# Splitting the last expert's down projection by output columns

### What does this kernel compute?

```python
def rmsnorm(x, g):
    x32 = x.astype(jnp.float32)
    y = x32 * lax.rsqrt(jnp.mean(x32 * x32, axis=-1, keepdims=True) + EPS)
    return (y * g.astype(jnp.float32)).astype(x.dtype)

def moe(x, w_router, b_router, w_gate, b_gate, w_up, b_up, w_down, b_down):
    ...
    for e in range(N_EXPERTS):
        g = jnp.minimum(xf @ w_gate[e] + b_gate[e], SWIGLU_LIMIT)
        u = jnp.clip(xf @ w_up[e] + b_up[e], -SWIGLU_LIMIT, SWIGLU_LIMIT)
        hdn = (u + 1.0) * (g * jax.nn.sigmoid(SWIGLU_ALPHA * g))
        out = out + combine[:, e:e + 1] * (hdn @ w_down[e] + b_down[e]).astype(jnp.float32)
    return out.astype(x.dtype).reshape(bsz, t, d)

# in layer():   y = h + moe(rmsnorm(h, g_ffn), ...)
# in reference(): y_prompt = rmsnorm(hp, g_final); y_sample = rmsnorm(hs, g_final)
```

### What does the change do?

The last expert's down weights are loaded by output columns (columns 0 to 511 of all 1024 rows in one slot, 512 to 1023 in the other), where before they were loaded by rows. The projection of the left columns is completed first, into one PSUM bank, that of the right into another. The left columns are copied, spread, added and squared apart from the right ones, and the two sums of squares are added. VectorE makes one of the copies of the right columns. The third tile's 32 rows are spread as two matmuls of 512 columns, where before they were four of 256 side by side. The filler matmuls ahead of the last chunk are gone, and one small square root stands ahead of the last expert's copies on ScalarE.

```diff
--- before.py
+++ after.py
@@ -306,6 +306,9 @@
         s_y = sem("piece_output_in_sbuf")
         s_sc = sem("output_spread_to_tokens")
         s_add = sem("output_added")
+        s_yb = sem("last_right_columns_in_sbuf")
+        s_sca = sem("last_left_columns_spread")
+        s_adda = sem("last_left_columns_added")
         s_sum = sem("output_complete")
         s_fin = sem("final_rows_ready")
         s_end = sem("results_stored")
@@ -497,12 +500,14 @@
                         load(e, gu_chunk(e, q), slot_of(gu_chunk(EARLY + 2, q)), "gu", q)
                     for q in range(2):
                         load(e - 1, d_chunk(e - 1, q), slot_of(d_chunk(EARLY + 1, q)), "d", q)
-                load(E - 1, d_chunk(E - 1, 0), slot_of(d_chunk(E - 1, 0)), "d", 0)
-                m = d_chunk(E - 1, 1)
-                sp.wait_ge(used, m - SLOTS + 1)
-                for h, here in enumerate((landed[slot_of(m)], s_last)):
-                    sp.dma_start(slot_half(MIX_CHUNKS + m, h),
-                                 w_down[E - 1, 1, :, h * HALF:(h + 1) * HALF]).then_inc(here, 16)
+                w_last = A["w_down"][0][E - 1].rearrange("(q p k) n -> q p k n", q=2, k=KQ)
+                for c in range(2):
+                    m = d_chunk(E - 1, c)
+                    sp.wait_ge(used, m - SLOTS + 1)
+                    for q in range(2):
+                        here = s_last if c + q == 2 else landed[slot_of(m)]
+                        sp.dma_start(slot_half(MIX_CHUNKS + m, q).rearrange("p (k n) -> p k n", k=KQ),
+                                     w_last[q, :, :, c * 512:(c + 1) * 512]).then_inc(here, 16)
 
 
                 def load_piece(e, n, r):
@@ -814,7 +819,17 @@
                 selection(E // 2 - 1)
                 turned(E - 1, 1)
                 output(E - 2, 0, d_chunk(E - 2, 1))
-                output(E - 1, 1, d_chunk(E - 1, 1), BK_X)
+                def last_output(c, halves, done):
+
+                    act.wait_ge(used, d_chunk(E - 1, c) + 1)
+                    for h in halves:
+                        ins = act.copy(y_e[CAP:2 * CAP, c * 512 + h * 256:c * 512 + (h + 1) * 256],
+                                       ps[h * CAP:(h + 1) * CAP, (BK_X, BK_D)[c], 0:256])
+                    ins.then_inc(done, 1)
+
+                act.activation(stat[:, 8 * TILES - 1:], ones[:, 0:1], ACT.Sqrt)
+                last_output(0, (0, 1), s_y)
+                last_output(1, (0,), s_yb)
 
                 def piece(e, n, r):
                     sigmoid(E + n)
@@ -822,12 +837,32 @@
                     turned(E + n, 0)
                     output(E + n, 0, N_CHUNKS + 6 * n + 5)
 
-                for i in range(TILES):
-                    act.wait_ge(s_add, TILES * (E // 2 - 1) + i + 1)
-                    square(i, h_tok[:, i, :], 0)
-                    if i:
-                        root(i - 1, 2 * TILES + i, 3)
-                root(TILES - 1, 3 * TILES, 3)
+                def last_square(i, c):
+
+                    if c == 0:
+                        act.wait_ge(s_adda, i + 1)
+                    else:
+                        act.wait_ge(s_add, TILES * (E // 2 - 1) + i + 1)
+                    at = (12, 0)[c] + i
+                    ins = act.activation(h_tok[:, i, c * 512:(c + 1) * 512], acc[:, i, c * 512:(c + 1) * 512], ACT.Square,
+                                         accum_out=stat[:, at:at + 1])
+                    if c == 1:
+                        ins.then_inc(s_sq, 1)
+
+                def last_root(i):
+
+                    act.wait_ge(s_ms, 2 * TILES + i + 1)
+                    act.activation(stat[:, 6 + i:7 + i], stat[:, 3 + i:4 + i], ACT.Sqrt, scale=1.0 / D).then_inc(s_root, 1)
+
+                last_square(0, 0)
+                last_square(1, 0)
+                last_square(0, 1)
+                last_square(1, 1)
+                last_root(0)
+                last_square(2, 0)
+                last_root(1)
+                last_square(2, 1)
+                last_root(2)
 
                 def norm_again():
                     act.wait_ge(s_sum, 1)
@@ -1272,21 +1307,59 @@
                 turn_hidden(E - 1)
                 down_chunk(0, 1, slots[1], fills[1])
                 slots, fills = ring_place(d_chunk, E - 1, 2, None)
-                down_bias(E - 1, 1, BK_X)
-                down_chunk(1, 0, slots[0], fills[0], BK_X)
+                last_ps = (BK_X, BK_D)
+
+                def last_down(c, q):
+
+                    w = ring[:, slots[c], q * HALF:(q + 1) * HALF].rearrange("p (k n) -> p k n", k=KQ)
+                    for k in range(KQ):
+                        for h in range(2):
+                            ins = nc.tensor.matmul(ps[h * CAP:(h + 1) * CAP, last_ps[c], 0:256], hid_t[:, 1, k, q, :],
+                                                   w[:, k, h * 256:(h + 1) * 256], start=False, stop=(q == 1 and k == KQ - 1))
+                    return ins
+
+                def last_bias(c):
+
+                    for h in range(2):
+                        at = c * 512 + h * 256
+                        nc.tensor.matmul(ps[h * CAP:(h + 1) * CAP, last_ps[c], 0:256], pick[:, 1, 1, :],
+                                         bias[:, 2, at:at + 256], start=True, stop=False)
+
+                def last_spread(i, c):
+
+                    n = min(P, T - i * P)
+                    ins = nc.tensor.matmul(ps[0:n, OUT_BANKS[i] + c, :], sel_t[:, i * P:i * P + n],
+                                           y_e[:, c * 512:(c + 1) * 512], start=True, stop=True)
+                    ins.then_inc((s_sca, s_sc)[c], 1)
+
+                pe.wait_ge(s_hts, E)
+                pe.wait_ge(s_pickd, E)
+                pe.wait_ge(s_xe, E)
+                last_bias(0)
+                pe.wait_ge(landed[slots[0]], fills[0])
+                for q in range(2):
+                    ins = last_down(0, q)
+                ins.then_inc(used, 1)
+                pe.wait_ge(s_y, E - 1)
+                last_bias(1)
+                pe.wait_ge(landed[slots[1]], fills[1] - 16)
+                last_down(1, 0)
+                pe.wait_ge(s_last, 16)
+                last_down(1, 1).then_inc(used, 1)
+
                 pe.wait_ge(s_gc, E)
                 pe.wait_ge(s_uc, E)
-                keep_warm(ps[:, BK_GU, :], 8)
-                last_rows = [ring[:, slots[1], t * D:(t + 1) * D] for t in range(4)]
-                pe.wait_ge(landed[slots[1]], fills[1] - 16)
-                down_rows(1, 4, last_rows[0:2], BK_X)
-                pe.wait_ge(s_last, 16)
-                down_rows(1, 6, last_rows[2:4], BK_X).then_inc(used, 1)
-
                 pe.wait_ge(s_add, TILES * (E // 2 - 1))
                 pe.wait_ge(s_hts, E)
-                for i in range(TILES):
-                    spread_tile(E - 1, E // 2 - 1, i, bk=OUT_BANKS[i])
+                pe.wait_ge(s_sts, E // 2)
+                pe.wait_ge(s_y, E)
+                last_spread(0, 0)
+                last_spread(1, 0)
+                pe.wait_ge(s_yb, 2)
+                last_spread(0, 1)
+                last_spread(1, 1)
+                last_spread(2, 0)
+                last_spread(2, 1)
 
                 def piece(e, n, r):
                     k, g = E + n, E // 2 + n
@@ -1703,11 +1776,34 @@
                 hidden(E - 1)
                 select_weighted(E - 1, 1, E // 2 - 1, rank)
 
-                add_tile(E // 2 - 1, 0, OUT_BANKS[0])
-                add_tile(E // 2 - 1, 1, OUT_BANKS[1])
-                mean_square(0, 2 * TILES + 1, 0)
-                add_tile(E // 2 - 1, 2, OUT_BANKS[2])
-                mean_square(1, 2 * TILES + 2, 0)
+                def last_add(i, c):
+
+                    g = E // 2 - 1
+                    if c == 0:
+                        dve.wait_ge(s_sca, i + 1)
+                    else:
+                        dve.wait_ge(s_sc, TILES * g + i + 1)
+                    dve.wait_ge(s_add, TILES * g)
+                    n = min(P, T - i * P)
+                    a = acc[0:n, i, c * 512:(c + 1) * 512]
+                    V.tensor_tensor(a, ps[0:n, OUT_BANKS[i] + c, :], a, ALU.add).then_inc((s_adda, s_add)[c], 1)
+
+                def last_mean(i):
+
+                    dve.wait_ge(s_sq, 2 * TILES + i + 1)
+                    V.tensor_scalar(stat[:, 3 + i:4 + i], stat[:, i:i + 1], stat[:, 12 + i:13 + i], D * EPS, ALU.add,
+                                    ALU.add).then_inc(s_ms, 1)
+
+                dve.wait_ge(used, d_chunk(E - 1, 1) + 1)
+                V.tensor_copy(y_e[CAP:2 * CAP, 768:1024], ps[CAP:2 * CAP, BK_D, 0:256]).then_inc(s_yb, 1)
+                last_add(0, 0)
+                last_add(1, 0)
+                last_add(0, 1)
+                last_add(1, 1)
+                last_mean(0)
+                last_add(2, 0)
+                last_add(2, 1)
+                last_mean(1)
 
                 def next_ranks(r):
                     dve.wait_ge(s_cnt, r)
@@ -1738,7 +1834,7 @@
 
                 dve.wait_ge(s_gfin, 16)
```

(2 more changed lines are left out.)

### What did one profiled run look like?

How to read it: one execution, slowest core, us unless ns; L and a number is a source line. 1 busy time by engine, 2 the same in 40 slices (tenths; PEclk the granted TensorE clock), 3 DMA queues, 4 the chain that set the end, 5 groups by cost and what they waited for, 6 DMA issues and landing times.

```text
span 1211.8 us, 15696 instructions
## 1 busy us (share of the span) xinstructions
PE 1114.9 (92%) x5815; PEld 510.7 (42%) x5816; DVE 425.3 (35%) x1011; ACT 161.8 (13%) x317; POOL 90.6 (7%) x124
## 2 busy tenths in 40 slices
PE   7999999999999989899998989898989898989895
PEld 5777777663433323233323232323333333333332
DVE  2899997542221212122221212121212222222122
ACT  3211146230101000000000000001010000000002
POOL 3555210120000000000000000000000000000000
PEclk8999999999999999999999999999999999999998
DMA  9983422569999999999999999999999999999993
GB/s 277 309 265 137 159 97 104 209 225 391 422 421 422 420 422 421 422 421 421 421 422 422 421 422 421 423 422 422 422 422 421 422 422 422 422 422 422 421 422 138
DMA packets 84689, 440.39 MB, mean 363 GB/s; under 512 B 7974, under 2 KB 30758, under 8 KB 35738
## 3 DMA queue, kind: packets, MB, share of 16 engines
q1 hardware_dynamic: 83482, 437.08, 89.2%
q0 software_dynamic: 1024, 2.77, 0.8%
q10 hardware_dynamic: 144, 0.00, 0.0%
HBM read 438.24 MB, written 2.43 MB: 364 GB/s over the span
## 4 chain that ended last, share of the span: by engine, by line
PE 69%; DMA 28%; DVE 1%; issue 1%; SPq 1%; ACT 1%; DVEq 0%
PE ps L1094 26%; DMA ring<-in_w_gate 25%; PE ps L886 13%; PE ps L1154 11%; PE ps L1184 5%; PE ps L1073 3%; PE ps L965 3%; PE ps L988 2%; DMA ring<-in_w_down 2%; PE ps L854 2%; DMA ring<-in_w_in 1%; PE ps L1086 1%; PE ps L956 1%; PE ps L1188 1%; PE ps L1075 1%
## 5 line engine op out<-in xcount | busy, mean ns | idle before, releaser
L1094 PE MATMUL ps<-ring,ws 128*64 128x512 f32 x2032 | 459.6, 596 | 50.3 <-DMA ring<-in_w_up 27.3
L1094 PEld LDWEIGHTS ps<-ring,ws 128*64 128x64 f32 x2032 | 139.1, 137 | 338.9 <-issue 239.3
L1154 PE MATMUL ps<-ring,ws 128*64 128x512 f32 x992 | 224.2, 595 | 10.6 <-DMA ring<-in_w_down 10.6
L886 PE MATMUL ps<-ws,ring 128*128 128x288 f32 x640 | 159.2, 411 | 2.7 <-DMA ring<-in_w_in 2.7
L886 PEld LDWEIGHTS ps<-ws,ring 128*128 128x128 f32 x640 | 123.2, 193 | 37.2 <-DMA ring<-in_w_in 2.9
L1154 PEld LDWEIGHTS ps<-ring,ws 128*64 128x64 f32 x992 | 67.7, 137 | 134.3 <-issue 108.7
L1626 DVE TENSOR_TENSOR acc<-ps,acc 128x1024 f32<-128x1024 f32 x32 | 39.2, 1225 | 216.5 <-PE ps L1184 216.5
L1603 DVE TENSOR_SCALAR ws<-ps 128x512 f32<-128x512 f32 x32 | 22.1, 691 | 203.5 <-PE ps L1094 203.5
L1422 DVE SCALAR_TENSOR_TENSOR ps<-ws,par,ps 128x256 f32<-128x256 f32 x232 | 91.8, 481 | 0.2 <-DVE ps L1422 0.2
L1608 DVE TENSOR_SCALAR ws<-ps 128x512 f32<-128x512 f32 x32 | 22.1, 691 | 161.1 <-PE ps L1094 161.1
L788 ACT COPY ws<-ps 64x512 f32<-64x512 f32 x64 | 37.1, 579 | 270.0 <-PE ps L1154 269.6
(11 more groups left out here) (214 smaller groups left out, 677.1 us busy)
## 6 DMA issues: line engine op xcount, KB each, us to landing
ring<-in_w_up SPq DMA_DIRECT2D x128, 1024.0 KB, 22.6
ring<-in_w_gate SPq DMA_DIRECT2D x126, 1024.0 KB, 22.5
ring<-in_w_down SPq DMA_DIRECT2D x124, 1024.0 KB, 22.5
ring<-in_w_in SPq DMA_DIRECT2D x20, 1024.0 KB, 11.9
ring<-in_w_conf_pw SPq DMA_DIRECT2D x4, 1024.0 KB, 6.2
ring<-in_w_out SPq DMA_DIRECT2D x4, 1024.0 KB, 6.2
ws<-in_w_gate SPq DMA_DIRECT2D x2, 1024.0 KB, 14.9
ws<-in_w_down SPq DMA_DIRECT2D x2, 1024.0 KB, 9.0
```

Source lines behind the costliest of these rows:

```text
L886: ins = nc.tensor.matmul(z[:, 0:T], w[:, k, i * P:(i + 1) * P], hn[:, k, :], start=(k == 0), stop=(k == NT - 1))
L1094: ins = nc.tensor.matmul(ps[h * CAP:(h + 1) * CAP, bk + q // 2, :], x_e[:, KQ * (q % 2) + t, b, :], w[:, t, h * 512:(h + 1) * 512], start= ...
L1154: ins = nc.tensor.matmul(ps[h * CAP:(h + 1) * CAP, bk, :], hid_t[:, b, k % KQ, k // KQ, :], w[:, h * 512:(h + 1) * 512], start=False, stop ...
```

### What were the times without the change?

| | |
|---|---|
| time, median of 3 runs | 1214.92 us (1211.57 to 1215.27) |
| time of the profiled execution | 1213.63 us |
| span of the profiled execution | 1211.8 us |
| TensorE busy | 1114.9 us (92%) |
| VectorE busy | 425.3 us (35%) |
| ScalarE busy | 161.8 us (13%) |
| HBM read | 438.24 MB, 364 GB/s over the span |
| chain that ended last, by engine | PE 69%, DMA 28%, DVE 1%, ACT 1% |

### What happened to the run time?

The kernel needs nearly the same time, 0.4% less.

The changed kernel takes 1208.34 us (median of 7 runs, 1206.79 to 1209.76) against 1212.98 us (1211.27 to 1215.27) of the kernel before on the same chip: a ratio of 0.996, 95% interval 0.995 to 0.9969. It is faster, by 4.6 us. The profiled execution took 1209.14 us, with a span of 1207.4 us (1211.8 before).

A forecast was written before the change was run, and what follows sets the result against it. Bound by the expert-weight stream up to the last down projection, then by a TensorE-ScalarE-VectorE chain; 0.9 + 2.4 = 3.3 us won gives 1211.6 us. Predicted 1211.5 us, 8 in 10 between 1208.2 and 1214.2.

The forecast's parts named there:

- The forecast's sum: Whole kernel: 0.9 us from the last projection plus 2.4 us from the tail, 3.3 us won, giving 1211.6 us.
- The projection's end: Last down projection: ends at about 1194.4 where it ended at 1195.34, 0.9 us won after a start 0.8 us later.
- The filler is pure cost: Last projection: 1.98 us of filler goes, halves again take 3.65 us each; from the same start it ends at about 1193.6.
- The weights land later: Last expert's weights: 2 KB runs at an estimated 357 GB/s land the first half 0.9 us later; start taken 0.8 later.
- The last landing: Last expert's weights: last landing 1.8 us later; a slip of more than 2 us was part of the slower case.
- 256-column matmuls hide their weight loads: Last projection: the two halves should again take 3.65 us each; loads not hidden belonged to the slower case.
- The strongest way to a slower kernel: Last projection: weight loads not hidden and landing over 2 us late, end near 1199, time 1216.5 us; slower given 0.06.
- The tail: After the projection: first row norm starts about 6.8 us later, third ends at 11.1 against 13.5 before; 2.4 us won.
- The table load: Tail: the table load of 1.28 us, which stood on the chain, is gone from it.

### Why was the prediction right in direction and too small?

The main cause: the gain is made of two parts, less a small price. Taking out the filler matmuls, which ran between the last two weight chunks to keep TensorE's clock up, shortens the last projection by 2.13 us (9.24 to 7.11 us in the kernel before without them and with the early table load, which alone left the 9.24). Split and early table load together shorten the tail, from the projection's end to the last norm's end, by 2.91 us (13.50 to 10.59 us). The price is 0.67 us for weights that arrive in runs of 2 KB, shown by loading as many bytes in runs of 8 KB, and 0.13 us (7.24 against 7.11) for the bias of the right columns, which now stands between the two halves of the projection. 2.13 + 2.91 - 0.67 - 0.13 = 4.24 us; from the issue of the last expert's first weights to the last norm's end the traces show 48.39 us before and 44.13 after, 4.26 less. The ratio of 0.996 (0.995 to 0.9969) agrees. Filler out and table early, with the weights still split by rows, take 3.28 us out of the same stretch; so the split by columns, the bulk of the change, brings about 1 us of the 4.26 on top of them: 1.77 us of tail (12.36 to 10.59), less the price.

The forecast was 1211.5 us, 3.4 below the 1214.92 known then, which is within 0.3%; the measured time lies in the range, near its lower end, and the gain is outside of 0.3%. In the seven runs behind the result the kernel before has a median of 1212.98 us, so about 2 of the 3.2 us between forecast and measured time are the starting point, and some 1.2 us the gain itself. The forecast's sum was 3.3 us where the span shows 4.40, and that is the step that failed: the mechanism was right, and both of its terms were too small. The projection's end was put at 0.9 us earlier and came 1.51 us earlier; the tail was put at 2.4 us shorter and is 2.91 us shorter. Point by point:

- **The filler is pure cost.** Forecast: it goes, and the projection ends 1.7 us earlier from the same start. Measured 2.00 us after the change, where the second bias fell between the halves and cost 0.11 on the chain. Right in mechanism, 0.3 us too small: the forecast charged 7.3 us for the two halves and 0.2 us for bias matmuls between them, 7.5 in all, where the run without filler puts the two halves through in 7.11 us and the changed kernel, with the bias, in 7.24.
- **The weights land later.** Forecast: a start 0.8 us later, from an estimate of 357 GB/s for runs of 2 KB (the two rates it names, 291 and 421, give 353). Measured: 386 to 389 GB/s where the same kernel with long runs moves 422 to 426, and a start 0.67 us later than with long runs (0.49 in the span, where the issue came 0.16 us earlier). The line through two points overstated the cost of a run. The 291 GB/s it leaned on came from the mixer, and not from runs of 1 KB alone: GpSimd's loads of biases took 10% of the DMA engines in the same 10 us. That 0.8 came so near is in part luck. The forecast counted only the first 2 MB, the left columns, at the low rate, which at the measured rate would be 0.4 us; but the low rate stands from 1178 on, 8.5 us ahead of the landing at 1186.55, and 388 in place of 421 GB/s over 8.5 us makes 0.7 us. The right columns' bytes were coming in beside the left ones': after that landing only about 1.1 MB of the 4 were left, by the rates of the windows. So a rate put too low and a stretch put too short all but cancelled. The Trainium skill, page "DMA: Bandwidth & Descriptors", section "Specifications", names 512 B as the smallest transfer that runs at line rate, by which runs of 2 KB would cost nothing. The trace does not agree: 387 to 389 GB/s against 422 to 426 in the same two stretches, 8 to 9% less, with the engines full both times; the measurement decides.
- **The last landing.** Forecast as possible trouble: not met. The last transfer, issued at 1178.1, lands 13.7 us later, at about 1191.8, and its weights are needed at about 1192.1 (the second half of the matmuls that run for 3.62 us from 1190.21), so there is no wait, but also hardly a margin.
- **256-column matmuls hide their weight loads.** Both halves take 3.62 to 3.67 us, as the 512-column ones did (3.65). The strongest way to a slower kernel, loads that do not hide, did not occur.
- **The tail.** "That is 2.4 us won" is 2.91 us in the trace, 0.5 us too small; with the projection's end (0.9 us forecast, 1.51 measured) it puts the gain clear of 0.3%. I had the first norm start 6.8 us after the projection and the third end at 11.1; they came at 6.41 and 10.59. The order of waits was the right one: left spreads at once, VectorE held by the spreads, three norms at the end. But the small operations between the last addition (ended 1200.01) and the first norm (1200.24) overlap in the trace and take 0.23 us together, where their records alone add up to 0.33 (0.19 and 0.14), and from the first norm's start to the third's end it is 4.18 us, not 4.3. Adding such pieces one behind another overstates a chain of short operations. That makes some 0.2 of the 0.5 us; where the rest was put in stays open, as the forecast does not list the durations it added up.
- **The table load.** Forecast: off the chain. Measured: yes, and what it is worth hangs on the neighbours. Alone in the kernel before it is worth 1.14 us, on top of the split 0.53, as VectorE's additions end nearly as late as the load would. The Trainium skill, page "ScalarE: Activation LUTs", section "What ACT_TABLE_LOAD costs", states about 1283 ns for the load and 1380 ns of drain for every switch of set. The trace agrees with the first, 1.28 us, and shows no such second part: in the chain before, the load started 0.02 us after the square's end, and the root 0.01 us after the load's.

So the parts are not additive in the tail: split alone 2.38 us, table alone 1.14, together 2.91.

The forecast of 1211.5 us lay 0.28% below the time known then, just inside the bound of 0.3%, and the chances were split over it: 0.50 for faster by more, 0.44 for within. With the tail and the projection's end at their measured sizes the sum is 4.4 us, 0.36%, and clear of the bound.

### What carries over to other kernels?

Ask of each filler that keeps a clock up whether the data behind it has landed by then. Here it ran for 1.98 us while the weights were all but in; without it the second chunk's matmuls followed with no wait, and the granted clock stayed at 1.00. And take the cheap lines apart from the large rewrite: two lines (filler out, table early) brought the time from 1212.77 to 1210.26 us (3.28 of the 4.26 us in the traces), while the split by itself, with 2.38 us less tail, gave about 1 us of it back to short runs and a second bias, kept the filler, and measured 0.9992, not told from no change.

### What did the runs show of the hardware?

- Transfers of 1 MB in runs of 2 KB reached 383 to 390 GB/s from 1180 to 1186 with the DMA engines full, in the two kernels that have them; in runs of 8 KB the changed kernel reached 422 to 426. Length and spacing of the runs changed together (2 KB out of every 4, against 8 KB out of every 16), and no run tells them apart. The queue's issuing instruction took up to 8.98 us of SyncE's time for one such transfer, where those of 8 KB runs in its place took 0.33 to 1.46; the last transfer was issued at 1178.1 us where the kernel before issued its last at 1165.9. Nothing else waited in SyncE's queue behind it here.
- Matmuls of 256 columns with 128 x 64 weights in f32 ran at the pace of those of 512 columns (32 of them in 3.67 us, where 16 of the wide ones took 3.65): 64 in 7.2 us with 64 weight loads of 137 ns, all hidden:

```profile
L1317 PE MATMUL ps<-ring,ws 128*64 128x256 f32 x64 | 7.2, 381 | 1.7 <-DMA ring<-in_w_down 1.7
L1317 PEld LDWEIGHTS ps<-ring,ws 128*64 128x64 f32 x64 | 4.5, 137 | 4.4 <-DMA ring<-in_w_down 2.2
```
